# A prompt mixer-in function of its own, with two sets of buffers and stages emitted one block ahead

**Trace summary.** The page is one execution under the profiler, slowest core; times in us unless marked ns, Lnnn a source line. Parts: engine busy times, 40 slices in busy tenths (PEclk is TensorE's granted clock), DMA queues, the critical chain, the costliest instruction groups (busy, mean ns, idle before and its releaser), DMA issues.

```text
span 11965.5 us, 116244 instructions; the slowest of 8 cores (11840.2 to 11965.5 us)
## 1 busy us (share of the span) xinstructions
PE 6039.4 (50%) x38876; PEld 3605.4 (30%) x38876; DVE 2388.3 (20%) x5673; ACT 3079.9 (26%) x5446; POOL 860.9 (7%) x1016
## 2 busy tenths in 40 slices
PE   0699999962222222222234444444345555555587
PEld 0244434431111111111122222222124444444334
DVE  1111111112333333333310000000011111111121
ACT  1111111113333333333333333333111111111121
POOL 4100000000000000000000000000011211221100
PEclk9999778985555555555555555555555555555598
DMA  9533333330000000000000000000112222222233
GB/s 278 180 125 122 104 104 116 136 129 23 19 21 22 22 19 21 22 22 19 21 23 1 1 1 1 1 1 1 44 63 68 71 69 69 69 69 70 93 116 116
DMA packets 310941, 739.96 MB, mean 62 GB/s; under 512 B 48981, under 2 KB 140645, under 8 KB 310360
## 3 DMA queue, kind: packets, MB, share of 16 engines
q1 hardware_dynamic: 219256, 426.89, 11.3%
q0 software_dynamic: 91104, 305.65, 7.6%
HBM read 610.33 MB, written 122.09 MB: 61 GB/s over the span
## 4 chain that ended last, share of the span: by engine, by line
PE 40%; ACT 17%; DVE 14%; DMA 12%; issue 11%; SPq 3%; DVEq 1%; ACTq 1%; another core or an unknown queue 0%; POOL 0%; POOLq 0%
DMA s_Gf<-ckv_cache,s_six 9%; PE f_pgffn L256 7%; PE f_puffn L260 7%; PE f_pyffn L273 7%; ACT a_pT L819 6%; PE a_ps L816 4%; PE a_pov L826 3%; DVE m_xcp L584 2%; PE s_ptb L937 2%; PE m_pxlp L562 2%; PE s_ptr L941 2%; DVE s_rT L943 1%; DVE s_G L934 1%; SPq L181 1%; DVE m_hsp L621 1%
## 5 line engine op out<-in xcount | busy, mean ns | idle before, releaser
L256 PE MATMUL f_pgffn<-f_xnTffn,f_wguffn 128*128 128x512 bf16 (+1 forms) x3872 | 943.0, 392 | 61.0 <-DMA f_wguffn<-ffn_WGU 33.0
L819 ACT ACTIVATE a_pT<-a_ps 128x512 bf16<-128x512 f32 x1088 | 649.6, 597 | 1201.6 <-PE a_ps L816 1201.6
L826 PE MATMUL a_pov<-a_Vh,a_pT 128*128 128x65 bf16 x4352 | 411.8, 236 | 1074.0 <-ACT a_pT L819 889.3
L260 PE MATMUL f_puffn<-f_xnTffn,f_wguffn 128*128 128x512 bf16 (+1 forms) x3872 | 919.5, 384 | 0.0
L273 PE MATMUL f_pyffn<-f_wdallffn,f_hTffn 128*128 128x512 bf16 x3608 | 824.8, 393 | 0.0
L816 PE MATMUL a_ps<-a_qT,St_KhT 96*128 96x128 bf16 x4352 | 666.2, 308 | 64.4 <-ACT a_qT L809 64.4
L826 PEld LDWEIGHTS a_pov<-a_Vh,a_pT 128*128 128x128 bf16 x4352 | 266.5, 117 | 1331.9 <-issue 1331.9
L637 PE MATMUL m_pxlp<-identf_sb,m_g2p 128*128 128x128 f32 x256 | 69.5, 427 | 1126.5 <-DVE m_g2p L634 1126.5
L263 ACT ACTIVATE f_sgffn<-f_pgffn 128x512 f32<-128x512 f32 (+1 forms) x484 | 275.0, 568 | 1342.5 <-PE f_pgffn L256 1342.0
L265 DVE TENSOR_TENSOR f_hTffn<-f_sgffn,f_puffn 128x512 bf16<-128x512 f32 (+1 forms) x484 | 315.1, 651 | 1501.0 <-PE f_puffn L260 1400.6
L256 PEld LDWEIGHTS f_pgffn<-f_xnTffn,f_wguffn 128*128 128x128 bf16 x3872 | 387.8, 104 | 532.2 <-issue 238.9
(11 more groups left out here) (321 smaller groups left out, 8202.9 us busy)
## 6 DMA issues: line engine op xcount, KB each, us to landing
f_wguffn<-ffn_WGU SPq DMA_DIRECT2D x484, 512.0 KB, 3.3
f_xtffn<-xp SPq DMA_DIRECT2D x16, 2048.0 KB, 10.3
X<-f_xtffn POOLq DMA_DIRECT2D x16, 2048.0 KB
m_x1p<-X SPq DMA_DIRECT2D x64, 512.0 KB, 3.2
wp_stgffn<-ffn_wg SPq DMA_DIRECT2D x44, 512.0 KB, 11.2
wp_stgffn<-ffn_wu SPq DMA_DIRECT2D x44, 512.0 KB, 12.1
wp_stgdffn<-ffn_wd SPq DMA_DIRECT2D x44, 512.0 KB, 11.7
ffn_WGU<-wp_obffn POOLq DMA_DIRECT2D x44, 512.0 KB
```

Of the source, the lines that this page charges most:

```text
L256: P.op('pe', lambda k=k: nc.tensor.matmul(pg[pb][:, 0:T], lhsT=wgu[wb][:, 0, k, :], rhs=xnT[:, k, 0:T], start=(k == 0), stop=(k == 7)), r= ...
L260: P.op('pe', lambda k=k: nc.tensor.matmul(pu[pb][:, 0:T], lhsT=wgu[wb][:, 1, k, :], rhs=xnT[:, k, 0:T], start=(k == 0), stop=(k == 7)), r= ...
L819: P.op('act', lambda: nc.scalar.activation(out=pT[sb][:, :, :], in_=p_s[sb][:, :, :], func=AF.Exp, scale=scale), r=[('ps', sb)], w=[('pT', ...
L826: P.op('pe', lambda: nc.tensor.matmul(po[:, 0:65], lhsT=pT[sb][:, i, :], rhs=Vh[hb][:, kb, :], start=(kb == 0), stop=(kb == nkb - 1)), r=[ ...
```

**Old kernel.**

| | before |
|---|---|
| median of 3 timings | 11908.9 us (11857.57 to 12112.5) |
| profiled execution | 11967.02 us |
| its span (slowest core; cores 11840.2 to 11965.5) | 11965.5 us |
| TensorE matmul busy, whole span | 6039.4 us (50%) |
| VectorE busy, whole span | 2388.3 us (20%) |
| ScalarE busy, whole span | 3079.9 us (26%) |
| first and last start of the mixer's first square (64 blocks) | 2725.2 us, 6001.3 us |

**Computes.**

```python
z = rmsnorm(x, mix_norm) @ w_in                     # 1024 -> 1440
x_l, g_l, c_q, c_kv, k_r = split(z, [512, 512, 256, 128, 32])
xc = causal_conv(x_l, conv0, conv_w, conv_b)        # 4 taps along the tokens
r = sigmoid(xc @ w_a + b_a); i = sigmoid(xc @ w_i + b_i)   # block diagonal
a = exp(-8 * r * softplus(-lam))
u = sqrt(1 - a * a) * (i * xc)
h[t] = a[t] * h[t - 1] + u[t]                       # scan over all 8192 tokens
y_lru = gelu(g_l) * h
q = rmsnorm(c_q, q_norm) @ w_q_up                   # 8 heads, the last 32 of 96 rotated
c_kv = rmsnorm(c_kv, kv_norm); k_r = rope(k_r)
```

**Modification.** The prompt part gets a function of its own. Its working tiles in SBUF exist twice, and a block uses the set of its parity. PSUM tiles still exist once. A block is cut in two: stage A loads, normalises, transposes, multiplies with w_in and copies all three products from PSUM to SBUF (in the kernel before, only the x part was copied, and the gate part and the remaining columns were read from PSUM where they were used). Stage B does the rest and reads the copies. Stage A of block n+1 is emitted ahead of stage B of block n. The last three x columns travel through a small tile named halo. The transposes of the result go to the tile p_ga, and the decode tokens keep the old function. In the diff, lines of stage B that differ from the old ones only in the buffer's index are left out.

```diff
@@ -400,7 +400,7 @@
             with ExitStack() as es3:
                 W['win'] = _tile(nc, es3, "W_win", [128, 8, DIN], BF16)
                 emit_small_prep(P, nc, es2, I, W)
-                emit_mixer_in(P, nc, W, St, I, O, S, cfg, sample=False)
+                emit_mixer_prompt(P, nc, W, St, I, O, S, cfg)
                 emit_mixer_in(P, nc, W, St, I, O, S, cfg, sample=True)
             emit_prompt_attn(P, nc, W, St, I, S, cfg)
             emit_sample_attn(P, nc, W, St, I, S, cfg, O)
@@ -990,6 +990,218 @@
...
+def emit_mixer_prompt(P, nc, W, St, I, O, S, cfg):
+    SEQ = cfg['SEQ']
+    nblk = SEQ // 128
+    tg = 'p'
+    with ExitStack() as es:
+        def two(name, shape, dt):
+            return [_tile(nc, es, f"mp_{name}{i}", shape, dt) for i in range(2)]
+        x1 = two('x1', [128, D], F32)
+        junk = _tile(nc, es, "mp_junk", [128, D], F32)
+        xn = two('xn', [128, D], BF16)
+        xnT = two('xnT', [128, 8, 128], BF16)
...
+        xlx = two('xlx', [128, 4, 131], F32)
+        gl = two('gl', [128, 4, 128], F32)
+        zc = two('zc', [128, 416], F32)
...
+        hp = _tile(nc, es, "mp_hp", [128, 4, 1], F32)
+        halo = _tile(nc, es, "mp_halo", [128, 4, 3], F32)
...
+        def stageA(blk):
+            b = blk % 2
+            k_ = lambda n: (n, b)
+            r0 = blk * 128
+            P.dma('sp', lambda: nc.sync.dma_start(out=x1[b][:, :], in_=S['X1'][r0:r0 + 128, :]), r=[('X1', blk)], w=[k_('x1')])
+            P.dma('sp', lambda: nc.sync.dma_start(out=cs[b][:, 0, :], in_=I['cosp'][r0:r0 + 128, :]), w=[k_('cs')])
+            P.dma('sp', lambda: nc.sync.dma_start(out=cs[b][:, 1, :], in_=I['sinp'][r0:r0 + 128, :]), w=[k_('cs')])
+            P.op('act', lambda: nc.scalar.activation(out=junk[:, :], in_=x1[b][:, :], func=AF.Square, accum_out=st[b][:, 0:1]),
+                 r=[k_('x1')], w=['junk', k_('st0')])
+            P.op('act', lambda: nc.scalar.activation(out=st[b][:, 0:1], in_=st[b][:, 0:1], func=AF.Sqrt, bias=EPS, scale=1.0 / D),
+                 r=[k_('st0')], w=[k_('st0')])
+            P.op('dve', lambda: nc.vector.reciprocal(out=st[b][:, 0:1], in_=st[b][:, 0:1]), r=[k_('st0')], w=[k_('st0')])
+            P.op('dve', lambda: nc.vector.tensor_scalar(out=xn[b][:, :], in0=x1[b][:, :], scalar1=st[b][:, 0:1], scalar2=None, op0=ALU.mult),
+                 r=[k_('x1'), k_('st0')], w=[k_('xn')])
+            for k in range(8):
+                P.op('pe', lambda: nc.tensor.transpose(out=p_tb[:, k, :], in_=xn[b][:, k * 128:(k + 1) * 128], identity=identb[:, :]),
+                     r=[k_('xn'), 'identb'], w=['ptb'], inc=(k == 7))
+            P.op('act', lambda: nc.scalar.copy(out=xnT[b][:, :, :], in_=p_tb[:, :, :]), r=['ptb'], w=[k_('xnT')])
+            for (pp, c0, key) in ((p_xl, 0, 'pxl'), (p_gl, 512, 'pgl')):
+                for j in range(4):
+                    for k in range(8):
+                        P.op('pe', lambda: nc.tensor.matmul(pp[:, j, :], lhsT=W['win'][:, k, c0 + j * 128:c0 + (j + 1) * 128],
+                                                            rhs=xnT[b][:, k, :], start=(k == 0), stop=(k == 7)),
+                             r=['Wsmall', k_('xnT')], w=[key], inc=(j == 3 and k == 7))
+            for k in range(8):
+                P.op('pe', lambda: nc.tensor.matmul(p_zc[:, 0:416], lhsT=xnT[b][:, k, :], rhs=W['win'][:, k, 1024:1440],
+                                                    start=(k == 0), stop=(k == 7)),
+                     r=['Wsmall', k_('xnT')], w=['pzc'], inc=(k == 7))
+            P.op('act', lambda: nc.scalar.copy(out=xlx[b][:, :, 3:131], in_=p_xl[:, :, :]), r=['pxl'], w=[k_('xlx')])
+            P.op('dve', lambda: nc.vector.tensor_copy(out=gl[b][:, :, :], in_=p_gl[:, :, :]), r=['pgl'], w=[k_('gl')])
+            P.op('act', lambda: nc.scalar.copy(out=zc[b][:, :], in_=p_zc[:, 0:416]), r=['pzc'], w=[k_('zc')])
+
+        def stageB(blk):
+            b = blk % 2
+            k_ = lambda n: (n, b)
+            r0 = blk * 128
+            if blk > 0:
+                P.op('dve', lambda: nc.vector.tensor_copy(out=xlx[b][:, :, 0:3], in_=halo[:, :, :]),
+                     r=['halo', k_('xlx')], w=[k_('xlx')])
+            P.op('dve', lambda: nc.vector.tensor_copy(out=halo[:, :, :], in_=xlx[b][:, :, 128:131]), r=[k_('xlx')], w=['halo'])
+            for j in range(4):
+                P.op('dve', lambda: nc.vector.tensor_scalar(out=xc[b][:, j, :], in0=xlx[b][:, j, 0:128], scalar1=chv[:, j * 4:j * 4 + 1],
+                                                            scalar2=chv[:, 16 + j:17 + j], op0=ALU.mult, op1=ALU.add),
+                     r=[k_('xlx'), 'Wsmall'], w=[k_('xc')])
+                for k in range(1, 4):
+                    P.op('dve', lambda: nc.vector.scalar_tensor_tensor(out=xc[b][:, j, :], in0=xlx[b][:, j, k:k + 128], scalar=chv[:, j * 4 + k:j * 4 + k + 1],
+                                                                       in1=xc[b][:, j, :], op0=ALU.mult, op1=ALU.add),
+                         r=[k_('xlx'), 'Wsmall', k_('xc')], w=[k_('xc')])
+            P.op('dve', lambda: nc.vector.tensor_copy(out=xcb[b][:, :, :], in_=xc[b][:, :, :]), r=[k_('xc')], w=[k_('xcb')])
...
+            P.op('act', lambda: nc.scalar.activation(out=g1[b][:, :, :], in_=gl[b][:, :, :], func=AF.Square), r=[k_('gl')], w=[k_('g1')])
...
+            for j in range(4):
+                P.op('pe', lambda: nc.tensor.transpose(out=p_ga[:, j, :], in_=g1[b][:, j, :], identity=identf[:, :]),
+                     r=[k_('g1'), 'identf'], w=['pga'], inc=(j == 3))
+            P.op('act', lambda: nc.scalar.copy(out=yl[b][:, :], in_=p_ga[:, :, :].rearrange("p j t -> p (j t)")), r=['pga'], w=[k_('yl')])
...
+            P.op('dve', lambda: nc.vector.tensor_scalar(out=cqn[b][:, :], in0=zc[b][:, 0:QL], scalar1=st[b][:, 1:2], scalar2=None, op0=ALU.mult),
+                 r=[k_('zc'), k_('st1')], w=[k_('cqn')])
...
+            P.op('act', lambda: nc.scalar.copy(out=St['ckvT'][:, blk * 128:(blk + 1) * 128], in_=p_tb[:, 0, :]), r=['ptb'], w=[('ckvT', blk)])
+            for kb in range(2):
+                P.op('act', lambda: nc.scalar.copy(out=St['KhT'][kb][64:96, blk * 128:(blk + 1) * 128], in_=p_tb[64:96, 1, :]),
+                     r=['ptb'], w=[('KhT', kb, blk)])
+        stageA(0)
+        for blk in range(nblk):
+            if blk + 1 < nblk:
+                stageA(blk + 1)
+            stageB(blk)
...
```

More of the change, by code:

```diff
@@ L990, in p_o_s @@
     return p_m[0:8, h * 64:(h + 1) * 64]
+def emit_mixer_prompt(P, nc, W, St, I, O, S, cfg):
[9 more added lines that the diff above has]
+        xnT = two('xnT', [128, 8, 128], BF16)
+        st = two('st', [128, 4], F32)
+        xlx = two('xlx', [128, 4, 131], F32)
+        gl = two('gl', [128, 4, 128], F32)
+        zc = two('zc', [128, 416], F32)
+        xc = two('xc', [128, 4, 128], F32)
+        xcb = two('xcb', [128, 4, 128], BF16)
+        rr = two('rr', [128, 4, 128], F32)
+        ii = two('ii', [128, 4, 128], F32)
+        aa = two('aa', [128, 4, 128], F32)
+        uu = two('uu', [128, 4, 128], F32)
+        hs = two('hs', [128, 4, 128], F32)
+        hp = _tile(nc, es, "mp_hp", [128, 4, 1], F32)
+        halo = _tile(nc, es, "mp_halo", [128, 4, 3], F32)
+        g1 = two('g1', [128, 4, 128], F32)
+        yl = two('yl', [128, DL], F32)
+        cs = two('cs', [128, 2, 16], F32)
+        cqn = two('cqn', [128, QL], BF16)
+        cqT = two('cqT', [128, 2, 128], BF16)
+        qf = two('qf', [128, 8, 96], F32)
+        qb = two('qb', [128, 8, 96], BF16)
+        rt = two('rt', [128, 4, 8, 16], F32)
+        ckv = two('ckv', [128, KVL], F32)
+        ckb = two('ckb', [128, KVL], BF16)
+        krf = two('krf', [128, RP], F32)
+        krt = two('krt', [128, 4, 16], F32)
+        kq = two('kq', [128, 96], BF16)
+        p_xl = _psum(nc, es, "mp_pxl", [128, 4, 128], F32)
+        p_gl = _psum(nc, es, "mp_pgl", [128, 4, 128], F32)
+        p_ga = _psum(nc, es, "mp_pga", [128, 4, 128], F32)
+        p_gi = _psum(nc, es, "mp_pgi", [128, 4, 128], F32)
+        p_zc = _psum(nc, es, "mp_pzc", [128, 512], F32)
+        p_q = _psum(nc, es, "mp_pq", [128, 2, 512], F32)
+        p_tb = _psum(nc, es, "mp_ptb", [128, 8, 128], BF16)
+        chv, cch = W['chv'], W['cch']
+        identb, identf = W['identb'], W['identf']
+        for i in range(2):
+            P.op('dve', lambda: nc.vector.memset(kq[i][:, :], 0.0), w=[('kq', i)])
+            P.op('dve', lambda: nc.vector.memset(xlx[i][:, :, :], 0.0), w=[('xlx', i)])
+        P.op('dve', lambda: nc.vector.memset(hp[:, :, :], 0.0), w=['hp'])
+        def stageA(blk):
[46 more added lines that the diff above has]
+            P.op('dve', lambda: nc.vector.tensor_copy(out=xcb[b][:, :, :], in_=xc[b][:, :, :]), r=[k_('xc')], w=[k_('xcb')])
+            for (pp, gi, key) in ((p_ga, 0, 'pga'), (p_gi, 1, 'pgi')):
+                for j in range(4):
```

(100 more changed lines are left out.)

**Predicted.** No engine was taken as the limit, but each block's chain hopping between engines. The later convolution start and halo copies add 2.75 us a block, times 64 is +176 us: 11909 + 176 = 12085 us, range 11980 to 12160.

**After the run.** Slower: a run takes 1.6% more time than it did.

The changed kernel takes 12101.22 us (median of 10), beside 11942.53 us for the kernel before (median of 10). The ratio is 1.0156 with a 95% interval of 1.0107 to 1.0204, so it is slower by 1.6%, or 186 us at that median (128 to 244 us). The ratios here leave out executions in which one die was disturbed, so they can differ a little from the quotient of two medians.

A forecast was written before the change was run, and what follows sets the result against it.

The forecast's parts named there:

- Early emission of stage A hides nothing: At block boundaries: engines run instructions in the order emitted, so stages A and B stay in series and little more overlaps.
- Doubled load buffers remove no wait: At ScalarE's squares of the next rows: the x rows are there by then, so double-buffered loads remove no wait.
- The gate copy delays the convolution by 2.4 us a block: On VectorE ahead of the convolution: waiting for the gate product adds 2.3 us, and its copy may take 0.1 us more.
- The halo copies: On VectorE: two small 0.17 us copies ahead of the convolution, one behind it gone; with gaps +0.35 us a block.
- Table loads and all else are unchanged: Everywhere outside the convolution's later start: nothing else changes, so no time is added or saved.
- The sum: Over the changed stretch: +2.75 us a block, times 64 blocks is +176 us.
- The way in which it could have ended faster: From squares to convolution: 9.4 us hidden in each block, giving 11307 us; chance of faster by over 2% 0.04.

**Why the prediction was right.**

The forecast was a slightly slower kernel, 12085 us; measured were 12101 us, a ratio of 1.0156. The mechanism was right, and one term of it was missing and one mis-sized, in opposite directions. That the two times are only 16 us apart is luck in part: the forecast started from 11909 us, and the kernel before later had a median of 11942.53 us.

The main cause: VectorE's copy of the gate part out of PSUM was placed ahead of the convolution, so the convolution waits for a product that it does not need, the next block's gate part in the changed kernel. With that one copy moved behind the convolution, and stage A in its own block, the changed stretch took 3354.7 us, against 3500.4 us with the copy ahead. That is 145.7 us, or 2.28 us a block, of the 168 us by which this stretch of 3500.4 us exceeds the 3332.4 us of the kernel before.

Step by step:

- Early emission of stage A hides nothing, since each engine's instructions run in the order emitted: right. With the stages back in plain order the stretch took 3500.4 us, and 3497.9 us with stage A a block ahead. ScalarE starts the squares 0.02 us after the end of the last key copies (0.03 us before the change), and VectorE idles 8.75 us with the ready convolution behind the gate copy. By the Trainium skill, page "PSUM — Partial Sum Buffer", section "Engine vs sequencer instructions", the queues of ScalarE, VectorE and GpSimdE are strictly first in, first out. The trace agrees: in all 64 blocks VectorE waited for the gate product (556.8 us in sum), never running the convolution first.
- Doubled load buffers remove no wait: borne out by the trace before. At the block boundary shown, the squares start 0.03 us after the end of the key copies, with no wait for the x rows; and in the stretch from 3300 to 5200 us ScalarE sat idle ahead of the squares for 0.9 us in sum, over 36 blocks. No run took the doubling away by itself.
- The gate copy delays the convolution by 2.4 us a block (2.3 us for the product and 0.1 us because the copy is longer): right in kind and nearly in size: 2.28 us measured. The gate copy took 0.69 us and the x copy 0.59 us, as assumed.
- The halo copies, with their gaps and the one copy that is gone, cost 0.35 us a block: mis-sized, it was about 0.18 us. In the kernel with stage A in its own block and the gate copy behind the convolution, on core 0, the convolution starts on average 0.46 us after the end of the x copy, where it was 0.11 us: 0.35 us for the two small copies ahead of it. But from its start to the end of the bf16 copy behind it, it takes 7.79 us, where it was 7.96 us, as the old copy of the last columns is gone: 0.17 us come back.
- Table loads and all else are unchanged: this step failed, without harm to the number. The transposes of the result start 0.59 us after VectorE's multiplication, where it was 0.26 us: 0.33 us a block, about 21 us in all, in every kernel with the new function. The trace has TensorE pass five waits on semaphores ahead of them in each of the 64 blocks, where it had two. In the kernel text p_ga has been read by four instructions, the sigmoids, by then, and each stands for one wait; p_xl had been read by one. All were done long before, so by estimate a wait that is already met costs 0.11 us here (0.33 / 3). No run put the old tile back, so this cause is read from the trace and not shown by an experiment. Against it, the query normalisation fell from 484 to 353 ns, since it now reads SBUF. By the Trainium skill, page "VectorE: DVE Perf Modes", section "Why PSUM operands drop a tier", a 32-bit operand in PSUM keeps VectorE at its 1x mode, as the mode that would be faster for it needs both SBUF read ports. The trace agrees for this one-input operation. The multiplications of two tensors on the gate part gained nothing: 687 ns with PSUM and 692 ns with SBUF.
- What the change added beside the gate copy is thus +0.18 us a block for the halo, +0.33 for the transposes, -0.13 for the normalisation and some hundredths either way. The kernel with the gate copy behind the convolution and stage A in its own block took 22.3 us more than the kernel before in this stretch, 0.35 us a block. That this is the very figure forecast for the halo copies alone is luck.
- The sum: 2.75 us a block forecast, 2.60 us measured (166.2 / 64). The range held; the gate copy's delay, 2.28 of the 2.60 us, carries it. The rest of the kernel has the same instructions as before.
- The way in which it could have ended faster, with stage A hidden in the gaps of stage B, was held for unlikely in this order of instructions. It was a property of the order alone: with the gate copy behind the convolution, the same instructions took 3068.1 us in this stretch, 264 us less than before the change.

**What to carry to other kernels.**

Emitting the next tile's stage early helps only if each engine has ready work in its queue at the point where it would wait. Walk each engine's list in program order and ask what stands behind every wait: here one 0.69 us copy, put ahead of 8 us of ready convolution, turned a gain of 264 us into a loss of 166 us. Copies out of PSUM for the next tile go behind the ready work of this one. Doubled buffers by themselves buy nothing where the trace shows no wait for them; the early stage does need them, since it writes tiles that stage B of the block before has yet to read.

When a change moves a result to another tile, count that tile's readers since it was last written, if the program waits for each of them: here the transposes into a tile with four readers started 0.33 us later than those into a tile with one.

**What the hardware showed.**

TensorE's granted clock rises in the middle of a block's products, and when it rises differs between two kernels with the same instructions. The changed kernel, from the transposes to the last product (columns as above, the granted clock is the third from the end):

```profile
3764.40:3766.70 2.30, 1.01 (x8) 0.77 (x8) 0.00 (x0) 1.01 (x1) 0.00 (x0) 0.50 0.01 2
3766.70:3770.10 3.40, 3.36 (x32) 3.39 (x33) 0.00 (x0) 0.00 (x0) 0.00 (x0) 0.50 0.00 0
3770.10:3772.40 2.30, 2.30 (x33) 2.30 (x32) 0.00 (x0) 0.59 (x1) 0.00 (x0) 0.73 0.00 0
3772.40:3774.20 1.80, 1.67 (x13) 0.78 (x10) 1.23 (x5) 0.00 (x0) 0.00 (x0) 1.00 0.00 0
```

The x product runs at 0.50 (1.2 GHz), the gate product at a mean of 0.73, the rest at 1.00 (2.4 GHz). In the whole stretch TensorE was busy for 818 of 3498 us. With the gate copy moved behind the convolution, the gate product had a mean of 0.59:

```profile
3726.00:3728.90 2.90, 2.90 (x34) 2.90 (x33) 1.83 (x5) 0.59 (x1) 0.00 (x0) 0.59 0.00 0
```

The groups by line of the slowest core between 3000 and 5000 us say the same of many blocks (count, busy us, mean ns), the changed kernel first, then the one with the copy moved:

```profile
L1065 PE MATMUL mp_pgl<-mp_xnT,W_win 128*128 128x128 bf16 x1184 | 93.0, 250 | 0.0
```

```profile
L1065 PE MATMUL mp_pgl<-mp_xnT,W_win 128*128 128x128 bf16 x1344 | 124.7, 276 | 0.0
```

A block's gate product took 2.97 us (124.7 / 42) there, and 2.51 us (93.0 / 37) in the changed kernel. That is 0.46 us for each of the 63 blocks that overlap, or 29 us, of the 50 us by which the gain fell short of 480 us. Another 7.5 us is the last block, which has no stage A ahead of it to hide. The means on core 0 are the same, 250 and 276 ns. Why the clock rises later there was not tried. As for the remaining 13 us or so, the block of the changed kernel from which the 7.5 us were read was not a mean one: from its squares to the first sigmoid it took 22.44 us, and the mean of the blocks is 22.09 us, so about 0.3 us a block of the expected gain was not there to be had. That is enough for the 13 us.
